# Transformer layer on one core: recurrence products on 32-row blocks, three-product merge, QKV by features

## What was changed

**QKV.** The weights become the stationary operand (`tile_pair`) and all 320 tokens move: 96 matmuls for a chunk, 48 for the narrow one. The result lies by features, so ScalarE copies it to `byfeat` (`hold`), TensorE transposes it in six pieces (`turn`), and ScalarE takes it to its old place. Norm and rotation come one chunk later.

**Recurrence.** Since a chunk has 16 or 8 tokens, no product inside chunks reaches out of a block of 32 tokens. All products up to Z are made on the ten diagonal blocks of 32x32 (four each for j = 0, 1, two for j = 2), each on its own rows and columns of TensorE. The inverse itself is built, as R (blocks of 32), and applied once (`za`, `zv`). VectorE's adds go over 96 columns for 384, and ScalarE copies smaller squares. `p` and `q` go by strips of 32 rows with only the chunks that lie in a strip: 128 or 256 columns for 512. For `rhat` and `y` GpSimd spreads the masked blocks over 128 columns (`GMx`), a new step after `gram`, in front of its gate cuts; it makes the copies for `p` and `q` of both heads at the start of the turn. `norm_out` is split into three pieces behind other steps, `save` stands behind `rhat`, TensorE's `bonus` product stands just before the scan, and `norms` at the start of the odd half. ScalarE's copy `alpha` is gone. There are more `settled(pe)`. TensorE's turns are written out for each pair instead of looped over: its list grows from 6965 to 8604 rows.

**Merge and output projection** use `Parts` and three passes. The high and low parts of `oT`, `yT` and `mT` are made in each stage's first chunk, and the gated sum comes one chunk later. One ring serves both stages.

```diff
+                def turn(c):
+                    pe.wait_ge(held, c + 1)
+                    if c >= 2:
+                        pe.wait_ge(taken, 2 * (c - 1))
+                    settled(pe)
+                    m = min(P, width(c))
+                    for i in range(2 if c < 10 else 1):
+                        for t, (t0, n) in enumerate(TOK):
+                            out = bank[4 + c % 2][0:n, 256 * t + P * i:256 * t + P * i + m] if t < 2 else bank[6 + c % 2][0:n, P * i:P * i + m]
+                            last = nc.tensor.transpose(out, byfeat[0:m, c % 2 * 2 + i, t0:t0 + n], ident[0:m, 0:m])
+                    last.then_inc(turned, 1)
...
+                        if c < 10:
+                            tile_pair(pe, parts, 0, g, bank[2 * (c % 2):2 * (c % 2) + 2], nL)
...
+        def tiles():
+
+            for j in range(3):
+                for r in range(4 if j < 2 else 2):
+                    yield j, slice(32 * r, 32 * r + 32)
...
-                with pe.Fori(1, NPAIR - 1) as p:
-                    turn(p, False, False)
-                turn(NPAIR - 1, False, True)
+                for p in range(1, NPAIR):
+                    turn(p, False, p == NPAIR - 1)
...
+                            for k, (weights, moving) in enumerate(((bT, AR), (kT, AR), (AR[:, 0, :], bT))):
+                                for r in range(4 if j < 2 else 2):
+                                    js = slice(j * P + 32 * r, j * P + 32 * r + 32)
+                                    out = bank[0][32 * r:32 * r + 32, 160 * j + 64 * k:160 * j + min(64 * k + 64, 160)]
+                                    if k < 2:
+                                        last = mm(out.rearrange("p (a b) -> p a b", b=32), weights[h, js], moving[h, :, js], start=True, stop=True)
+                                    else:
+                                        last = mm(out, weights[h, js], moving[h, js], start=True, stop=True)
+                        PE.done(f"gram{e}", last)
...
+                            mm(bank[6][r, 64 * j:64 * j + 32], NP[r, 0, j, 32:64], NP[r, 0, j, 0:32], start=True, stop=True)
+                        for j, r in tiles():
+                            last = mm(bank[6][r, 64 * j + 32:64 * j + 64], NP[r, 0, j, 0:32], NP[r, 0, j, 32:64], start=True, stop=True)
+                        PE.done(f"n2_{e}", last)
+                        pe.wait_ge(DV.sem, DV.at(f"r0_{e}", p))
+                        settled(pe)
+                        for j, r in tiles():
+                            last = mm(bank[1][r, 32 * j:32 * j + 32], NP[r, 0, j, 0:32], R[r, j, :], start=True, stop=True)
+                        PE.done(f"r1_{e}", last)
...
+                            last = mm(bank[3][r, j * HD:(j + 1) * HD], R[r, j, :], Z[r, j, HD:P], start=True, stop=True)
+                        PE.done(f"zv_{e}", last)
...
+                        def lane(j, r, part):
+                            rows_ = slice(32 * r, 32 * r + 32)
+                            if j < 2:
+                                return rows_, bank[2 * part + r % 2][64 * (r // 2):64 * (r // 2) + 64, 128 * j:128 * j + 128], slice(128 * j, 128 * j + 128)
+                            return rows_, bank[(4, 6 - e)[part]][64 * r:64 * r + 64, 0:256], slice(256, 512)
+
+                        def by_rows(j, weights, moving, part, start, stop):
+
+                            for r in range(4 if j < 2 else 2):
+                                rows_, out, cols = lane(j, r, part)
+                                last = mm(out, weights[rows_, :], moving[rows_, cols], start=start, stop=stop)
+                            return last
...
+                        for s_, groups in enumerate(((0, 1), (2,))):
+                            pe.wait_ge(PL.sem, PL.at(f"m{s_}_{e}", p))
+                            for j in groups:
+                                last = by_rows(j, Z[:, j, 0:HD], Bm[:, e, :], 0, True, True)
+                            PE.done(f"p{s_}_{e}", last)
+                            pe.wait_ge(DV.sem, DV.at(f"{('zv_', 'rhat')[s_]}{e}", p))
+                            for j in groups:
+                                by_rows(j, tm[:, 2, j, h], Vm[:, e, :], 1, True, False)
+                                last = by_rows(j, tm[:, 1, j, h], Wm, 1, False, True)
+                            PE.done(f"q{s_}_{e}", last)
...
+                            DV.done(f"r{l + 1}_{e}", tt(R, R, bank[1 + l % 2][:, 0:96].rearrange("p (a b) -> p a b", a=3), ALU.add))
+                            if (e, l) == (0, 0) and not first:
+                                norm_scale(p - 1)
+                            if (e, l) == (0, 1) and not first:
+                                norm_add(p - 1)
                             prepare(f"z{l}_{e}", p, final)
...
+                            dst = NP[:, l % 2] if l < 2 else NP[:, 0, :, 0:32]
+                            src = bank[5 + l % 2][:, 0:192 if l < 2 else 96].rearrange("p (a b) -> p a b", a=3)
+                            AC.done(f"n{l + 1}_{e}", nc.scalar.copy(dst, src))
+                            if (e, l) == (1, 0) and not final:
+                                root(p + 1)
...
+                    for e in range(2):
+                        pool.wait_ge(DV.sem, DV.at(f"gram{e}", p))
+                        if e == 1:
+                            pool.wait_ge(PE.sem, PE.at("y0", p))
...
+                            k = 1 + 2 * i
+                            m = chunk[:, 6:10].unsqueeze(1).unsqueeze(3).to_broadcast([P, 2, 4, 32])
+                            src = GM[:, 0:2, 32 * k:32 * k + 32].unsqueeze(2).to_broadcast([P, 2, 4, 32])
+                            nc.gpsimd.tensor_tensor(GMx[:, 0:2, i, :].rearrange("p j (a b) -> p j a b", b=32), src, m, ALU.mult)
+                            m = chunk[0:64, 6:8].unsqueeze(2).to_broadcast([64, 2, 32])
+                            src = kind(2, k, slice(0, 64)).unsqueeze(1).to_broadcast([64, 2, 32])
+                            last = nc.gpsimd.tensor_tensor(GMx[0:64, 2, i, 0:64].rearrange("p (a b) -> p a b", b=32), src, m, ALU.mult)
+                        PL.done(f"x{e}", last)
...
-                            for h in range(2):
-                                for k in range(8):
-                                    last = nc.tensor.matmul(bank[4 * u + 2 * s + h][:, 0:NT], direct[:, 2 * u + s, k, h * P:(h + 1) * P], src[:, k, :], start=k == 0, stop=k == 7)
-                            last.then_inc(multiplied, 1)
...
+                        for m, s in enumerate(ORDER):
+                            for q in range(2):
+                                g = 4 * u + 2 * m + q
+                                parts.ready(pe, ii * 8, g)
+                                if first and u == 0:
+                                    pe.wait_ge(low, 4 * g + 4)
+                                for h in range(2):
+                                    cols = slice(h * P, (h + 1) * P)
+                                    for kk in range(4):
+                                        k = 4 * q + kk
+                                        last = three_passes(bank[4 * u + 2 * s + h][:, 0:NT], parts.hi[:, g % 4, kk, cols], parts.lo[:, g % 4, kk, cols],
+                                                            srcH[s][:, k, :], srcL[s][:, k, :], True, k == 0, k == 7)
+                                last.then_inc(parts.used, 1)
```

608 lines of the change are left out of this document (337 added, 271 removed).

## The computation

```python
p = rms_norm(x, norm_g) @ w_in                       # mixer_inputs: p_q, p_cmp, p_sel, p_win, p_gate, ...
...
def wkv_scan(r, decay, k, v, kk, a, s0):
    def step(S, inp):
        r_t, w_t, k_t, v_t, kk_t, a_t = inp
        sa = jnp.einsum('bhvk,bhk->bhv', S, kk_t)
        S = (S * w_t[:, :, None, :] - sa[..., None] * (kk_t * a_t)[:, :, None, :]
             + v_t[..., None] * k_t[:, :, None, :])
        return S, jnp.einsum('bhvk,bhk->bhv', S, r_t)
...
def merge_out(x, o_att, y_rw, p_merge, w_a, w_b, w_o):
    g_a, g_b = jnp.split(p_merge, 2, axis=-1)
    m = jax.nn.sigmoid(g_a) * (o_att @ w_a) + jax.nn.sigmoid(g_b) * (y_rw @ w_b)
    return x + m @ w_o
```

## Where the time went without the edit

| quantity | value |
|---|---|
| median of three runs | 3146.51 us (3144.09 to 3147.22) |
| time of the profiled execution | 3141.98 us |
| its span | 3140.1 us |
| TensorE busy | 2795.1 us (89%) |
| VectorE busy | 1435.1 us (46%) |
| ScalarE busy | 955.6 us (30%) |
| GpSimd busy | 536.3 us (17%) |
| HBM traffic | 357.00 MB read, 27.94 MB written |

### Profiler output for the unedited kernel

One profiled execution on the slowest core, in us unless ns is written; L12 is line 12 of the kernel. 1 busy time (PEld: TensorE's weight loads), 2 busy tenths in 40 slices (PEclk: granted clock), 3 DMA queues, 4 the chain that ended last, 5 costly groups with the idle time before them and its releaser, 6 DMA issues. The chain is left out here.

```text
span 3140.1 us, 53620 instructions
## 1 busy us (share of the span) xinstructions
PE 2795.1 (89%) x19131; PEld 2364.2 (75%) x19131; DVE 1435.1 (46%) x2621; ACT 955.6 (30%) x1898; POOL 536.3 (17%) x616
## 2 busy tenths in 40 slices
PE   6898875676699699999999979898999999999999
PEld 4896653333499577777777747577999899999898
DVE  4542433444355355555555411006666643566633
ACT  3222322232333333333323210003444332344332
POOL 0000006545000143333334300000000000000000
PEclk9995556777799799999999989998999999999999
DMA  5730017557454122222222154423444354444353
GB/s 174 239 110 10 0 38 231 193 195 241 156 165 134 35 62 56 54 61 60 58 61 62 48 196 140 130 94 108 153 144 151 120 159 149 140 143 152 119 163 112
DMA packets 369288, 378.23 MB, mean 120 GB/s; under 512 B 37114, under 2 KB 329037, under 8 KB 367897
## 3 DMA queue, kind: packets, MB, share of 16 engines
q1 hardware_dynamic: 363444, 359.25, 38.0%
q0 software_dynamic: 1296, 13.11, 1.1%
q10 hardware_dynamic: 4438, 4.40, 0.5%
HBM read 357.00 MB, written 27.94 MB: 123 GB/s over the span
## 5 line engine op out<-in xcount | busy, mean ns | idle before, releaser
L229 DVE TENSOR_TENSOR ffn_lo<-ffn_raw,ffn_hi 128x1024 fp32r<-128x1024 f32 x264 | 319.6, 1223 | 365.9 <-ACT ffn_hi L225 365.6
L340 PE MATMUL bank<-n_hi,ffn_hi 128*128 128x320 f32 x1408 | 438.0, 311 | 14.9 <-DVE ffn_lo L229 14.9
L225 ACT CAST ffn_hi<-ffn_raw 128x1024 fp32r<-128x1024 f32 x264 | 275.7, 1049 | 557.1 <-PE bank L340 524.6
L340 PE MATMUL bank<-n_lo_ffn,ffn_hi 128*128 128x320 f32 x1408 | 436.8, 310 | 0.0
L340 PE MATMUL bank<-n_hi,ffn_lo 128*128 128x320 f32 x1408 | 436.6, 310 | 0.0
L340 PEld LDWEIGHTS bank<-n_hi,ffn_hi 128*128 128x128 f32 x1408 | 265.9, 189 | 16.2 <-issue 16.0
L340 PEld LDWEIGHTS bank<-n_lo_ffn,ffn_hi 128*128 128x128 f32 x1408 | 265.9, 189 | 0.0
L340 PEld LDWEIGHTS bank<-n_hi,ffn_lo 128*128 128x128 f32 x1408 | 265.9, 189 | 0.0
L340 PE MATMUL bank<-g_hi,ffn_hi 128*128 128x320 f32 x704 | 219.9, 312 | 13.5 <-DVE ffn_lo L229 13.5
L2030 POOL TENSOR_TENSOR gate_low<-work,gate_high 128x512 fp32r<-128x512 f32 x128 | 166.5, 1301 | 368.4 <-ACT gate_high L1912 368.4
L340 PE MATMUL bank<-g_lo,ffn_hi 128*128 128x320 f32 x704 | 218.9, 311 | 0.0
(11 more groups left out here) (393 smaller groups left out, 5744.3 us busy)
## 6 DMA issues: line engine op xcount, KB each, us to landing
ffn_raw<-w_up SPq DMA_DIRECT2D x176, 512.0 KB, 3.7
ffn_raw<-w_down SPq DMA_DIRECT2D x88, 512.0 KB, 3.6
ring_attention<-cache_kv_sel SPq DMA_DIRECT2D x128, 256.0 KB, 3.6
work<-w_in SPq DMA_DIRECT2D x128, 256.0 KB, 2.8
work<-cache_kv_cmp SPq DMA_DIRECT2D x96, 256.0 KB, 3.6
shift_raw<-w_in SPq DMA_DIRECT2D x48, 512.0 KB, 3.7
qkv_raw<-w_in SPq DMA_DIRECT2D x40, 512.0 KB, 4.4
ring_out<-w_out SPq DMA_DIRECT2D x16, 1024.0 KB, 5.4
```

The costliest lines, as they stand in the source:

```text
L225: self.nc.scalar.copy(self.hi[:, j % 4, :, 0:n], self.raw[:, j % 4, :, 0:n]).then_inc(self.rounded, 1)
L229: self.nc.vector.tensor_tensor(self.lo[:, j % 4, :, 0:n], self.raw[:, j % 4, :, 0:n], self.hi[:, j % 4, :, 0:n].bitcast(F32), ALU.subtract ...
L340: ins = nc.tensor.matmul(out, lhs, rhs, start=first and n == 0, stop=last and n == 2)
```

## Expected

TensorE's own sequence was taken to bound the kernel. QKV -20, recurrence -168, merge and output projection -62 sum to -250: 3146.5 - 250 = 2897 us, own bounds 2868 to 2964; the range 2868 to 2985 takes in chain and fetching.

## Timing with the edit

Faster: a run takes 7.2% less time than it did.

The changed kernel took 2920.74 us (median, 2916.37 to 2928.54), the kernel before 3146.86 beside it: a ratio of 0.9285, 95% interval 0.9263 to 0.9306. It saves 226 us; 250 were forecast, and the time lies in the range of 2868 to 2985. The profiled execution has a span of 2918.2 us against 3140.1.

What follows compares the result with a forecast made beforehand.

Steps and rivals of the forecast that it cites:

- QKV, -20: QKV projection by features: 10 us from seven steady chunks and 10 from the narrow last chunk; bounds -8 and -26.
- Small products, 3.9 us a half turn: Recurrence: 140 small f32 matmuls on 32x32 blocks at 0.028 us each, two records per matmul, take 3.9 us.
- The bound of 0.045 per product: Recurrence: upper price per small f32 matmul, from L1812 in the scan; +2.4 us per half turn, +38 in all.
- the prediction's variant of a fixed price: Small products: about 60 cycles per matmul instruction, 25 ns a record, 3.1 us more per half turn, 2946 us.
- p and q, 2.6 us without their drains: Recurrence's state products: 4608 columns take 2.6 us with three of four row strips overlapping, 7.7 one behind the other.
- The stall goes: Recurrence, even half turn: TensorE's 2.5 us stall goes, the reciprocal standing beside n2 and a 96-column add replacing 384.
- what was said to be late next: Even half turn: r2 behind the same reciprocal; r1's add waits up to 2.1 us, TensorE has about 2.5 us work.
- On the other engines the edit is free: Recurrence: GpSimd busy 35.7 and VectorE 52.3 of 92 us; in a turn of 71 both keep a quarter spare.
- The rival of the chain: VectorE and ScalarE pace the half turn: 0.5 us uncovered per link, +4 per half, +64, 2961 us; chance 0.14.
- Fetching: Rival: fetching TensorE's unrolled program, nine packets a turn with 1 us exposed each, +72, 2969 us; chance 0.06.
- Banks and clock: Rivals: row strips in one PSUM bank don't overlap, 3039 us, chance 0.10; TensorE's clock falls, 3244 us, chance 0.04.
- Merge and output projection, -62: Both stages: 51 us from three passes replacing plain f32, about 11 from earlier starts; bounds -45 and -70.

Runs made afterwards that it cites:

- the orders repaired: Changed kernel with ScalarE's gate takes, VectorE's preparation of the next pair and GpSimd's masked copies all moved: 2890.0 us, ratio 0.9181 to the kernel before.

## Review

### Where the prediction was right and where not

- **The bound.** TensorE's sequence sets the time; cutting it by 241 us of busy time (2795.1 to 2554.3) cut the span by 222. Right in the main. The 19 us between the two are waits that came, mostly in the recurrence: its six turns have 38 us idle where they had 24.
- **QKV, -20.** It was -31, outside of the bounds of -8 to -26. The form of 320 columns cost 14.1 us a chunk where 13.97 were put. The transposes with their drain were mis-sized: 1.5 us were put, 0.6 measured. The narrow chunk was put at 10.5 us with part of it at the low clock; the clock held at 1.00 and it took 7.4.
- **Small products, 3.9 us a half turn.** The price of 0.014 us a record, taken from L1128, was high: a group of 20 records without a wait takes 0.16 to 0.21 us for 32 columns, about 0.009 each. 0.33 for 64 columns is 0.016. The bound of 0.045 per product was not needed, and the prediction's variant of a fixed price, 0.025 us a record, is not borne out.
- **p and q, 2.6 us without their drains.** The row strips overlap: by the distances of the starts TensorE spends 38.5 us in 12 half turns there, 3.2 each with drains and waits, where one behind the other they need 7.7. The 2.6 was too low by at most 0.6, and part of the drains stood in the sum by themselves.
- **The stall goes.** It did: no product waits for the reciprocal for more than 0.4 us. The step that failed is what was said to be late next. I looked at r2 behind the reciprocal, and it waited once. Late were the third add, ahead of za, behind the logs of the next pair (1.4 us a turn), and the second, ahead of r3, behind `norm_scale` and the preparation's reciprocal (0.7). Those steps I had not followed.
- **"On the other engines the edit is free."** This is the step that failed most. I compared busy times (52.3 and 35.7 of 92 us), and they do leave room. But ScalarE's take ahead of za (0.8 us a turn) and behind p1 (0.5) and VectorE's steps between the adds were on the chain, and VectorE's operations grew when GpSimd ran. In all TensorE waits 3.6 us a turn for R's adds and ScalarE's copies, near the 4 that would have made the forecast wrong. The sum did hold 1.8 us a turn for such waits, but at the wrong place: it put them on the copies of n1, n2 and n3, for which the trace lists no wait. The turn was 74.4 us for 71.3; with the orders repaired it is 70.3. The rival of the chain was given 8 us a turn and a chance of 0.14; about half of it came.
- **Fetching.** Nine packets a turn were right. 1 us exposed for each was not: the gaps that can be the fetch are 1.0 us a turn.
- **Banks and clock.** Neither rival came: 0.33 us for ten blocks, a clock of 0.98 over six turns.
- **Merge and output projection, -62.** It was -54. The pace was right (a piece in 3.5 us); the earlier starts were put at 11 us and gave 5.5, most likely because the first weights share the DMA engines with 3840 KB of oT and xT that either kernel reads back there. The prediction took the size of the first load for the cause and had not looked at them.

Three errors (QKV +11, recurrence -26, merge -8) partly cancelled, which is luck: a total that is 10% off hides a part that is 50% off.

### What to carry to other kernels

When the products of a chain shrink to a fraction, every step that stands between two links on VectorE or ScalarE has to be looked at again, one engine's list at a time: order alone was worth 31 to 33 us here, while the trace of the kernel before lists no wait of TensorE for ScalarE in six turns. Compare not only busy times but who stands ahead of whom, and look for GpSimd beside VectorE operations on the chain that read two SBUF tiles; moving it shortened such an operation here from 2.08 to 0.26 us, though not the turn. A gap that the profile puts down to nothing can be a wait all the same: compare its end with the end of what the kernel makes it wait for. A loop body that grows may cost time at its jump; look for a gap at the loop's head and for instruction packets before the loop is written out or kept.

### What the runs showed of the hardware

- Ten 32x32 blocks of plain f32, round four row strips and into one PSUM bank, take 0.16 to 0.21 us for 32 columns and 0.33 us for 64, where 64 columns one behind the other would be 1.07; strip by strip they take 0.50.
- A TensorE loop of some 650 matmul records a turn had six instruction packets in its first pass, none in the next five, and no gap at its jump; one of 1138 had ten or eleven packets in each pass and 3.5 to 4.0 us of standstill at each jump back. Written out, the first kept its time (ratio 1.0005, 0.9996 to 1.0014).
- A VectorE operation of 0.26 us with both inputs in SBUF took 2.08 us when it came during a run of GpSimd operations of 0.61 us each: it was held for about three of them, and ended while the run went on.
- At the start of the merge 3840 KB of read-backs issued by GpSimd had 94.6% of the DMA engines' time in 5 us, and the weights issued by SyncE 7.5%.
